# Moving block 0's u projections behind the last output product, with block 1's split z in the ring's place and new queue and step orders

## The chip, the cores and the metric

The kernel runs on the 8 cores of one Trainium2 chip (two dies of four cores), one program on all of them, without exchange between cores. The metric is the device time of the slowest core in microseconds: the median of the runs. One execution was also recorded by the hardware profiler on its slowest core.

## What is computed

One layer of a streaming encoder for a prompt of 1024 frames and a sample of 32 frames, width 1024, in float32:

```
h = x + 0.5 * rms(swiglu(rms(x, g), w_in[1024, 5632], w_out[2816, 1024]), g)      # FFN 1
z = rms(h, g);  proj = z @ w_in[1024, 3072] + b_in
u_ssm, u_pool, gates = proj[:512], proj[512:1024], sigmoid(proj[1024:])
v = B_bar(u_ssm) per group;  s = scan(a * s + v)        # 32 groups, 64 complex states, all time steps
y = gelu(Re(C s) + d * u_ssm);  y_ssm = glu(y @ w_glu[512, 2048])
y_pool = einsum(windowed_mean(u_pool) - u_pool, pool_w) * scale
h = h + rms((g_ssm * y_ssm + g_pool * y_pool) @ w_out[1024, 1024], g)
h = h + 0.5 * rms(swiglu(rms(h, g), w_in[1024, 5632], w_out[2816, 1024]), g)      # FFN 2
```

## The kernel before

**Tiling.** A core owns 17 chunks of 8 frames (N = 136 columns), and computes FFN 1 and the SSM's input u for 128 chunks (1024 columns) up to its own end, so that it can scan its states from the past by itself. Those columns lie in two blocks of 512: block 0 holds the later half with the owned columns, block 1 the earlier one. In this wide part every float32 product is made of three products of parts ("hi" and "lo", `three`, L380 to L386); ScalarE writes the hi part of a weight piece (`split_hi`, L374), VectorE the lo part (`split_lo`, L379).

**Stages, in TensorE's order.** (1) `pe_in`: 22 steps of FFN 1's first product. (2) `SECOND`, a list written out by hand: steps `late 0..10` (block 0's output product, all 8 tiles of the width), `low 0..10` and `high 0..10` (block 1's, four tiles at a time, banks C), each low or high step 24 matmuls of 512 columns; among them `stat`/`spread` (a norm's column sums through TensorE), and `ulate 0..3`, u of block 0, 24 such matmuls each. Behind `high 10` stand `pool 0..3` and `gate 0`, plain float32 products over the owned columns. (3) `uearly 0..3`, u of block 1: the first three go k by k as parts of z arrive (`pe_uearly`), the fourth follows with `stat 5` and `spread 5` in it. (4) `MIX_ORDER`: `gate 1..15`, and per group of eight SSM groups j the steps `states j` (PE), the scan (VectorE, `dve_states`), `ends j` (VectorE), `y j` (PE, then VectorE), `gelu j`. (5) the pool product, `glu`, `wout`, FFN 2 over the owned 136 columns.

**Weights of the wide part.** SyncE loads pieces of 512 KB in the order of `PIECES_A` into 4 raw slots; a load waits for the split of the piece four before. Split pieces go to a ring of 5 slots in `split_parts`; a split waits until the products of the piece five before are done. Four pieces, `mix 0..3` (u's weights), are loaded in steps `low 1..4` and have places of their own in `z_parts` behind word 8192.

**Norms.** `residual(b, i)`, i = 0..9, is VectorE's work on tile i of block b: scale the product's tile into `ta` (L621), add it to x (L625), and write the lo part of z two tiles behind (L493). ScalarE writes z's hi part (L489) and the square (L405) of each tile, GpSimd adds the squares up (L427). Block 0's tiles are spread over `low 4..10` by `LATE_TILES`, block 1's come in one go after `pool 3`. z of both blocks lies in the same place (`z2_hi`, `z2_lo`, words 0 to 8191 of `z_parts`).

**u and tables.** `dve_scale` (L990) and `act_bias` (L1007) write a tile of u, ScalarE stores it to `u_dram` (256 KB), and `sp_ur` (L1070) reads it back in the scan's layout into `raw_reg`: 8 transfers of 64 KB for two tiles and one block. `sp_table(j)` (L1058) loads 2 MB of SSM tables, 0 and 1 into `split_reg` after `high 10`. The owned weights (`sp_own`, L1403, 512 KB each) use 21 slots; units 0 to 4 (pool 0..3, gate 0) can be loaded early, units 5 to 10 wait for `uearly 2`, 11 to 20 for `uearly 3`. SyncE issues all of this in one order, and each wait holds what is behind it:

```python
            sp_own(sp, 3, 5)
            sp_table(sp, 0)
            sp_ur(sp, 0, 0)
            sp_ur(sp, 1, 0)
            sp_table(sp, 1)
            sp_own(sp, 5, 9)
            sp_ur(sp, 0, 1)
            sp_own(sp, 9, 11)
            sp_ur(sp, 1, 1)
            sp_table(sp, 2)
            sp_table(sp, 3)
            sp_own(sp, 11, 30)
```

Of the kernel before, what the change touches and what calls it, by code (L numbers as in the profile page):

```python
# [10 lines left out]
F32 = mybir.dt.float32  # L11
# [98 lines left out]
def words(text):  # L110
# [24 lines left out]
def blocks():  # L135

    begin, done, n = {}, {}, 0
    order = [(IN, h) for h in range(HT)] + SECOND + [("uearly", j) for j in range(4)]
# [40 lines left out]
def layer(nc, a, outs):  # L179
    y_out, state_out_, pool_out_ = outs  # L180
    ctx = ExitStack()
    with ctx:
# [52 lines left out]
        z2_hi, z2_lo = view(z_parts, 0, DT, BW), view(z_parts, 4096, DT, BW)  # L235
# [13 lines left out]
        def prep(*shape):  # L249
# [22 lines left out]
        table = [view(split_reg, 0, T_END), view(split_reg, 4096, T_END), view(acc_reg, 4096, T_END), view(x_reg, 4096, T_END)]  # L272
# [11 lines left out]
        y_own, merged = view(split_reg, 0, 4, N), view(split_reg, 544, DT, N)  # L284
        pool_part, glu_t = view(split_reg, 1632, DT, N), view(split_reg, 2720, 4, N)
# [3 lines left out]
                   + [(z_reg, 8192 + 1024 * i) for i in range(8)] + [(z_reg, 1024 * i) for i in range(8)])  # L289
# [24 lines left out]
        ur_loaded = [[sem(f"ur_loaded{pair}{b}") for b in range(NB)] for pair in range(2)]  # L314
# [170 lines left out]
        def z2_hi_part(act, b, m):  # L485
            act.wait_ge(h_done, DT * b + m + 1)
            if m == 0:
                act.wait_ge(pe_block, DONE["ulate", 3] if b else DONE[IN, HT - 1])
            nc.scalar.activation(z2_hi[:, m, :], xres[b][:, m, :], ACT.Copy, scale=vec(V_PREM + m)).then_inc(zhi_done, 1)  # L489

        def z2_lo_part(dve, b, m):
            dve.wait_ge(zhi_done, 16 + DT * b + m + 1)
            stt(z2_lo[:, m, :], xres[b][:, m, :], vec(V_PREM + m), z2_hi[:, m, :].bitcast(F32),  # L493
                ALU.mult, ALU.subtract).then_inc(z_ready, 1)
# [120 lines left out]
        def residual(dve, b, i):  # L615

            if i < DT:
# [3 lines left out]
                stt(ta[:, i % 2, :], acc[b][:, i, :], vec(V_POST1 + i), ROW[2 + 2 * b], ALU.mult, ALU.mult).then_inc(t_done, 1)  # L621
            if 1 <= i <= DT:
                dve.wait_ge(t_done, DT * b + i)
                x = xres[b][:, i - 1, :]
                stt(x, ta[:, (i - 1) % 2, :], 0.5, x, ALU.mult, ALU.add).then_inc(h_done, 1)  # L625
# [322 lines left out]
        def pe_uearly(pe, tiles, between):

            for k in range(DT):  # L950
                if 0 in tiles:
                    pe.wait_ge(z_ready, 16 + DT + k + 1)
                for j in tiles:
                    if k == 0:
                        mix_bank_free(pe, ("uearly", j))
# [906 lines left out]
```

## Time and profile before

| | |
|---|---|
| median of 3 runs | 1106.6 us (1105.39 to 1122.15) |
| profiled execution: device time | 1108.97 us |
| profiled execution: span of the slowest core | 1107.2 us |
| spans of the 8 cores | 1099.7 to 1107.2 us |
| TensorE busy | 1039.5 us, 94% of the span |
| VectorE, ScalarE, GpSimd busy | 487.9, 250.4, 118.6 us |
| read from and written to HBM | 137.42 and 23.43 MB |

The profiled execution lies 2.4 us above the median; its span leaves out 1.8 us of its device time. "PEclk" in the profile is the clock granted to TensorE as a share of 2.4 GHz (0.5 is 1.2 GHz). TensorE's busy time counts overlapping instructions once.

### The profile page before, as it was taken

How to read it: one execution, taken by the hardware profiler on the slowest of the kernel's cores; microseconds unless marked ns; L12 is line 12 of the kernel's file. 1: busy time of each engine (PE TensorE's matmuls, PEld its weight loads, DVE VectorE, ACT ScalarE, POOL GpSimd, SP SyncE). 2: the span in 40 equal slices, each digit the busy share in tenths (PEclk: the TensorE clock that was granted, in tenths of full speed). 3: DMA queues.
4: the chain of work that ended last, by engine and by line, in shares of the span. 5: the costliest groups of instructions: out<-in, count | busy, mean ns of one | idle time of the engine just before them, and what ended most of it. 6: DMA issues, size and time to landing. Idle time of an engine off the chain costs nothing.

```text
span 1107.2 us, 13652 instructions; the slowest of 8 cores (1099.7 to 1107.2 us)
## 1 busy us (share of the span) xinstructions
PE 1039.5 (94%) x5544; PEld 893.7 (81%) x5544; DVE 487.9 (44%) x828; ACT 250.4 (23%) x375; POOL 118.6 (11%) x231
## 2 busy tenths in 40 slices
PE   7999999999999999999999979899986695999997
PEld 5888888888888888888888858688866695999997
DVE  7432434534476663523232557723381682332202
ACT  6421111111111111112232345533242010220000
POOL 6300004700000000000000021210145000000000
PEclk9999999999999999999999989899988787999999
DMA  9152231232345656552564565434367967969930
GB/s 280 51 136 67 67 95 58 67 96 66 77 110 105 144 93 144 111 112 74 155 191 152 145 194 175 152 115 143 96 161 195 312 208 221 315 178 285 283 118 21
DMA packets 71214, 159.64 MB, mean 144 GB/s; under 512 B 19824, under 2 KB 29552, under 8 KB 70640
## 3 DMA queue, kind: packets, MB, share of 16 engines
q1 hardware_dynamic: 69424, 156.40, 50.9%
q10 hardware_dynamic: 1728, 2.38, 0.6%
q8 instruction: 44, 0.72, 0.3%
q14 instruction: 18, 0.15, 0.1%
HBM read 137.42 MB, written 23.43 MB: 145 GB/s over the span
## 4 chain that ended last, share of the span: by engine, by line
PE 84%; DVE 7%; DMA 4%; ACT 2%; SPq 1%; issue 1%; POOL 0%; ACTq 0%; POOLq 0%; DVEq 0%
PE bank L384 21%; PE bank L386 21%; PE bank L385 21%; PE bank L1360 7%; PE bank L1386 4%; PE bank L973 3%; DVE split_parts_sb L379 2%; PE bank L1270 2%; DMA z_own_sb<-w_own 2%; PE bank L1301 1%; DVE z_parts_sb L482 1%; DVE ta_sb L621 1%; DVE x_reg_sb L625 1%; SPq L1070 1%; ACT split_parts_sb L374 1%
## 5 line engine op out<-in xcount | busy, mean ns | idle before, releaser
L384 PE MATMUL bank<-z_parts_sb,split_parts_sb 128*128 128x512 f32 x704 | 276.4, 393 | 7.8 <-DVE z_parts_sb L482 5.7
L386 PE MATMUL bank<-z_parts_sb,split_parts_sb 128*128 128x512 f32 x704 | 274.7, 390 | 0.0
L385 PE MATMUL bank<-z_parts_sb,split_parts_sb 128*128 128x512 f32 x704 | 274.5, 390 | 0.0
L379 DVE TENSOR_TENSOR split_parts_sb<-raw_reg_sb,split_parts_sb 128x1024 fp32r<-128x1024 f32 x121 | 147.3, 1257 | 159.2 <-ACT split_parts_sb L374 157.9
L374 ACT ACTIVATE split_parts_sb<-raw_reg_sb 128x1024 fp32r<-128x1024 f32 x121 | 123.5, 1051 | 320.8 <-PE bank L386 308.6
L384 PEld LDWEIGHTS bank<-z_parts_sb,split_parts_sb 128*128 128x128 f32 x704 | 132.6, 188 | 39.6 <-DVE z_parts_sb L482 7.3
L386 PEld LDWEIGHTS bank<-z_parts_sb,split_parts_sb 128*128 128x128 f32 x704 | 132.4, 188 | 27.9
L385 PEld LDWEIGHTS bank<-z_parts_sb,split_parts_sb 128*128 128x128 f32 x704 | 132.6, 188 | 26.8
L384 PE MATMUL bank<-split_parts_sb 128*128 128x512 f32 x352 | 139.8, 397 | 11.7 <-DVE split_parts_sb L379 8.9
L386 PE MATMUL bank<-split_parts_sb 128*128 128x512 f32 x352 | 139.2, 395 | 0.0
L385 PE MATMUL bank<-split_parts_sb 128*128 128x512 f32 x352 | 139.1, 395 | 0.0
L384 PEld LDWEIGHTS bank<-split_parts_sb 128*128 128x128 f32 x352 | 67.5, 192 | 27.1 <-DVE split_parts_sb L379 10.0
L579 DVE TENSOR_TENSOR tb_sb<-bank,rstd_sb 128x512 f32<-128x512 f32 x44 | 30.4, 690 | 131.0 <-PE bank L386 130.6
L386 PEld LDWEIGHTS bank<-split_parts_sb 128*128 128x128 f32 x352 | 67.3, 191 | 14.4
L385 PEld LDWEIGHTS bank<-split_parts_sb 128*128 128x128 f32 x352 | 67.4, 192 | 14.2
L601 ACT ACTIVATE ta_sb<-ta_sb 128x512 f32<-128x512 f32 x44 | 27.5, 632 | 201.7 <-DVE ta_sb L574 201.7
L1360 PE MATMUL bank<-split_own_sb,z_own_sb 128*128 128x136 f32 x544 | 66.5, 284 | 3.7 <-ACT split_own_sb L1347 3.6
L1360 PEld LDWEIGHTS bank<-split_own_sb,z_own_sb 128*128 128x128 f32 x544 | 65.3, 194 | 4.6 <-issue 3.1
L574 DVE TENSOR_TENSOR ta_sb<-bank,rstd_sb 128x512 f32<-128x512 f32 x44 | 29.9, 688 | 85.1 <-PE bank L386 80.0
L427 POOL TENSOR_TENSOR ssum_sb<-ssum_sb,sq_sb 128x512 f32<-128x512 f32 x34 | 48.6, 1430 | 103.4 <-ACT sq_sb L405 101.1
L427 POOL TENSOR_TENSOR ssum_sb<-sq_sb 128x512 f32<-128x512 f32 x5 | 7.8, 1550 | 474.3 <-ACT sq_sb L405 474.3
L973 PE MATMUL bank<-acc_reg_sb,z_own_sb 128*128 128x136 f32 x240 | 37.1, 322 | 17.8 <-DMA z_own_sb<-w_own 16.5
(259 smaller groups left out, 956.9 us busy)
## 6 DMA issues: line engine op xcount, KB each, us to landing
raw_reg_sb<-w_prefix SPq DMA_DIRECT2D x92, 512.0 KB, 5.9
z_own_sb<-w_own SPq DMA_DIRECT2D x78, 512.0 KB, 5.6
raw_reg_sb<-hid_dram SPq DMA_DIRECT2D x33, 512.0 KB, 5.0
hid_dram<-hid_reg_sb SPq DMA_DIRECT2D x44, 256.0 KB, 2.5
tables_dram<-acc_reg_sb SPq DMA_DIRECT2D x12, 512.0 KB, 7.1
hid_reg_sb<-w_own SPq DMA_DIRECT2D x10, 512.0 KB, 6.2
split_own_sb<-w_own SPq DMA_DIRECT2D x10, 512.0 KB, 6.4
x_reg_sb<-x SPq DMA_DIRECT2D x8, 512.0 KB, 12.1
```

Source lines behind the costliest of these rows:

```text
L374: nc.scalar.activation(hi, w_raw[p.at % RAW_SLOTS], ACT.Copy).then_inc(w_hi_done, 1)
L379: tt(lo, w_raw[p.at % RAW_SLOTS], hi.bitcast(F32), ALU.subtract).then_inc(w_ready, 1)
L384: nc.tensor.matmul(out, lh, rh_, start=first, stop=False)
L385: nc.tensor.matmul(out, lh, rl, start=False, stop=False)
L386: return nc.tensor.matmul(out, ll, rh_, start=False, stop=last)
L427: nc.gpsimd.tensor_tensor(ssum[:, J % 2, :], sq[:, 0, :] if m == 1 else ssum[:, J % 2, :], sq[:, m % 2, :], ALU.add).then_inc(sum_done, 1)
L574: tt(ta[:, b, :], A[b][:, :], rstd[:, cols(b)], ALU.mult).then_inc(ta_done, 1)
L579: tt(tb[:, b, :], B[b][:, :], rstd[:, cols(b)], ALU.mult).then_inc(tb_done, 1)
L601: nc.scalar.activation(ta[:, b, :], ta[:, b, :], ACT.Silu).then_inc(silu_done, 1)
L973: mm = nc.tensor.matmul(out if what == "pool" else by_frame(out, OWN), own_w[u % OWN_SLOTS][:, k * P:(k + 1) * P], z, start=(k == 0), stop ...
L1360: mm = nc.tensor.matmul((A, B)[q][h % 2][:, 0:N], w[:, k * P:(k + 1) * P], z2[:, k, :], start=(k == 0), stop=(k == DT - 1))
L1386: mm = nc.tensor.matmul(O_BANK[m][:, 0:N], w[:, m * P:(m + 1) * P], hid2[:, h, :], start=(h == 0), stop=(h == HT - 1))
```

## The change

- `mix 0..3` are loaded and split in `high 6..9` instead of `low 1..4`.
- `ulate 0..3` leave the high steps and stand behind `high 10`, before the pool products, with `stat 4` and `spread 4` among them. `stat 2`/`spread 2` come two steps later, `stat 3`/`spread 3` after `high 6` and `high 7`. `gate 0` goes to `MIX_ORDER`.
- `LATE_TILES` gives one tile of block 0 to each of `low 6..10` and `high 0..4`; its evictions and squares are spread over `low 0..3`; block 1's squares 0 to 2 go to `high 8..10`. Scaling and bias of u and pool tiles are set between block 1's tiles.
- z of block 1 goes to words 0 to 8191 of `split_parts` (it waits for `high 10`); tables 0 and 1 go to `z_reg` (they wait for `ulate 3`); the owned weights' last 8 slots, `y_own`, `merged`, `pool_part` and `glu_t` change regions with them. `residual` uses `tb` for `ta`.
- All of u uses one function, `pe_u`; `uearly` is no longer fed k by k: it waits for all of block 1's z and stands behind `stat 5`.
- `sp_ur` takes one tile: 8 transfers of 32 KB for a tile and block, 64 in all for 32. Tables 1, 2 and 3 are issued ahead of the owned weights from unit 5.
- `MIX_ORDER` begins with `states 0`; `gate 6` and all later ones stand behind `states 3`, where `gate 11` and the later ones did.

```diff
-    plan += [(LOW, g, [("hid", (1, g)), ("half", (g, 0))] + ([("mix", g - 1)] if 1 <= g <= 4 else [])) for g in range(HG)]
-    plan += [(HIGH, g, [("hid", (1, g)), ("half", (g, 1))]) for g in range(HG)]
+    plan += [(LOW, g, [("hid", (1, g)), ("half", (g, 0))]) for g in range(HG)]
+    plan += [(HIGH, g, [("hid", (1, g)), ("half", (g, 1))] + ([("mix", g - 6)] if 6 <= g < 10 else [])) for g in range(HG)]
...
-    low 0, low 1, low 2, stat 2, low 3, spread 2, low 4, low 5, low 6, low 7, low 8, low 9, low 10,
-    high 0, high 1, stat 3, ulate 0, high 2, spread 3, ulate 1, high 3, ulate 2, high 4, high 5, ulate 3,
-    high 6, high 7, high 8, high 9, high 10,
-    pool 0, pool 1, pool 2, stat 4, pool 3, spread 4, gate 0""")
+    low 0, low 1, low 2, low 3, low 4, stat 2, low 5, spread 2, low 6, low 7, low 8, low 9, low 10,
+    high 0, high 1, high 2, high 3, high 4, high 5, high 6, stat 3, high 7, spread 3, high 8, high 9, high 10,
+    ulate 0, stat 4, ulate 1, spread 4, ulate 2, ulate 3, pool 0, pool 1, pool 2, pool 3, stat 5, uearly 0, spread 5,
+    uearly 1, uearly 2, uearly 3""")
...
-    gate 1, gate 2, gate 3, gate 4, gate 5, states 0, gate 6, ends 0, states 1, gate 7, gate 8, ends 1, y 0, states 2,
-    gelu 0, gate 9, gate 10, ends 2, y 1, states 3, gelu 1, gate 11, gate 12, ends 3, y 2, gate 13, gelu 2, gate 14,
-    y 3, gate 15, gelu 3""")
+    states 0, gate 0, gate 1, ends 0, states 1, gate 2, gate 3, y 0, ends 1, states 2, gelu 0, gate 4, gate 5, y 1,
+    ends 2, states 3, gelu 1, gate 6, gate 7, y 2, ends 3, gate 8, gelu 2, gate 9, y 3, gate 10, gelu 3, gate 11,
+    gate 12, gate 13, gate 14, gate 15""")
...
-        z2_hi, z2_lo = view(z_parts, 0, DT, BW), view(z_parts, 4096, DT, BW)
+        z2_hi, z2_lo = ([view(r, at, DT, BW) for r in (z_parts, split_parts)] for at in (0, 4096))
...
-                act.wait_ge(pe_block, DONE["ulate", 3] if b else DONE[IN, HT - 1])
+                act.wait_ge(pe_block, DONE[HIGH, HG - 1] if b else DONE[IN, HT - 1])
...
-        def pe_ulate(pe, j):
+        def pe_u(pe, what, j):
+            b = int(what == "uearly")
             p = MIX_PIECE[j]
             pe.wait_ge(w_ready, p.at + 1)
-            pe.wait_ge(z_ready, 16 + DT)
+            pe.wait_ge(z_ready, 16 + DT * (b + 1))
...
+        def sp_ur(sp, j, b):
+
+            sp.wait_ge(u_stored[j], 16 * (b + 1))
+            if not j and not b:
                 sp.wait_ge(w_ready, N_PIECES)
             chunks = slice(0, KB) if b else slice(KB, K)
+            src = u_dram[b, j].rearrange("(g c) t -> c g t", c=GC)
             for s in range(L):
+                sp.dma_start(ur[j][GC * s:GC * s + GC, :, chunks], src[:, :, s * KB:(s + 1) * KB]).then_inc(ur_loaded[j][b], 16)
...
             sp_own(sp, 3, 5)
-            sp_table(sp, 0)
             sp_ur(sp, 0, 0)
             sp_ur(sp, 1, 0)
+            sp_ur(sp, 2, 0)
+            sp_table(sp, 0)
+            sp_ur(sp, 3, 0)
             sp_table(sp, 1)
-            sp_own(sp, 5, 9)
+            sp_table(sp, 2)
             sp_ur(sp, 0, 1)
-            sp_own(sp, 9, 11)
+            sp_table(sp, 3)
             sp_ur(sp, 1, 1)
-            sp_table(sp, 2)
-            sp_table(sp, 3)
-            sp_own(sp, 11, 30)
+            sp_own(sp, 5, 11)
+            sp_ur(sp, 2, 1)
+            sp_own(sp, 11, 13)
+            sp_ur(sp, 3, 1)
+            sp_own(sp, 13, 30)
             sp_load_y(sp, 0, 2)
...
-        LATE_TILES = {4: (0, 1), 5: (2,), 6: (3,), 7: (4,), 8: (5, 6), 9: (7,), 10: (8, 9)}
+        LATE_TILES = {(LOW, 6 + i) if i < 5 else (HIGH, i - 5): i for i in range(DT + 2)}
...
-                if g == 0:
-                    for m in range(DT):
-                        square_out(act, 0, m)
+                if g < 4:
+                    square_out(act, 0, 2 * g)
+                    square_out(act, 0, 2 * g + 1)
...
+            between = {2: ("ulate", 2), 5: ("ulate", 3), 7: ("pool", 0), 9: ("pool", 1)}
             for i in range(DT + 2):
                 residual(dve, 1, i)
+                if i in between:
+                    dve_scale(dve, *between[i])
+            dve_scale(dve, "pool", 2)
             recip(dve, 5)
+            dve_scale(dve, "pool", 3)
```

## Rows read from the trace of the kernel before

**Rows 1.** The page: the span.
```profile
span 1107.2 us, 13652 instructions; the slowest of 8 cores (1099.7 to 1107.2 us)
```

**Rows 2.** Busy time by stretch: length, busy us of each engine (records), clock, DMA share, GB/s.
```profile
629.00:794.30 165.30, 152.30 (x660) 124.51 (x658) 83.44 (x89) 70.27 (x92) 23.60 (x18) 0.96 0.47 140
794.30:837.20 42.90, 38.78 (x203) 32.81 (x202) 24.39 (x32) 14.08 (x26) 22.95 (x41) 0.92 0.69 178
837.20:932.00 94.80, 64.01 (x520) 62.02 (x518) 50.95 (x141) 11.90 (x26) 10.11 (x40) 0.80 0.78 233
```

**Rows 3.** Waits of TensorE from 560 to 1000: for whom, total us, times, longest.
```profile
PE bank L973 <- DMA z_own_sb<-w_own: 16.5, 2, 9.2
PE bank L384 <- DVE split_parts_sb L379: 8.9, 2, 6.4
PE bank L384 <- DVE acc_reg_sb L605: 2.8, 1, 2.8
```

**Rows 4.** Timeline of ScalarE around the last late step: start, us, instruction, idle before.
```profile
618.56 2.96 ACT L374 ACTIVATE split_parts_sb<-raw_reg_sb 128x1024 fp32r<-128x1024 f32 x3 [7.92 <-PE bank L386]
629.44 2.01 ACT L374 ACTIVATE split_parts_sb<-raw_reg_sb 128x1024 fp32r<-128x1024 f32 x2 [7.92 <-PE bank L386]
```

**Rows 5.** Chain of work in order of time, one low step with a tile: start, us, what.
```profile
675.25 0.61 ACT sq_sb L405
...
676.85 2.60 DVE split_parts_sb L379 x2
...
681.38 0.61 ACT sq_sb L405
```

**Rows 6.** Chain of work, from the end of the high steps to u's bias.
```profile
794.33 6.20 PE bank L973 x48
...
837.15 0.91 PE bank L466 x8
...
838.71 0.70 DVE ta_sb L990
839.44 0.73 ACT x_reg_sb L1007
```

**Rows 7.** Timeline of VectorE: block 1's first tile, a slow addition, the last parts of z.
```profile
805.05 1.41 DVE L621 SCALAR_TENSOR_TENSOR ta_sb<-acc_reg_sb,vecs_sb,std_sb 128x512 f32<-128x512 f32 x2 [1.20 <-ACT std_sb L472]
...
812.65 1.76 DVE L625 SCALAR_TENSOR_TENSOR x_reg_sb<-ta_sb,x_reg_sb 128x512 f32<-128x512 f32 x1
...
825.60 1.62 DVE L493 SCALAR_TENSOR_TENSOR z_parts_sb<-x_reg_sb,vecs_sb,z_parts_sb 128x512 fp32r<-128x512 f32 x2
```

**Rows 8.** Timeline of GpSimd: the last four sums of block 1's squares.
```profile
793.76 5.51 POOL L427 TENSOR_TENSOR ssum_sb<-ssum_sb,sq_sb 128x512 f32<-128x512 f32 x4 [63.79 <-ACT sq_sb L405]
```

**Rows 9.** Timeline of VectorE: the first scan instruction of states 2 and of states 3.
```profile
886.80 0.68 DVE L1097 TENSOR_TENSOR tb_sb<-state_cols_sb,mask_sb 128x512 f32<-128x512 f32 x1
...
898.11 0.68 DVE L1097 TENSOR_TENSOR tb_sb<-state_cols_sb,mask_sb 128x512 f32<-128x512 f32 x1
```

**Rows 10.** Chain of work: states 2, two gates, the start of y 3, y's store, glu's start.
```profile
884.85 1.90 PE bank L1087 x32
886.75 3.90 PE bank L973 x32
...
912.50 0.43 PE bank L1157 x4
...
918.91 6.23 DMA y_dram<-tb_sb
...
932.05 18.08 PE bank L1270 x128
```

**Rows 11.** Timeline of SyncE: reads of block 0's u, of block 1's, and ten owned weights.
```profile
795.75 16.79 SPq L1070 DMA_DIRECT2D raw_reg_sb<-u_dram  x16
...
843.44 4.08 SPq L1070 DMA_DIRECT2D raw_reg_sb<-u_dram  x8
...
856.92 14.89 SPq L1403 DMA_DIRECT2D z_own_sb<-w_own  x10
```

More of the change, by code:

```diff
@@ L137, in blocks @@
     begin, done, n = {}, {}, 0
-    order = [(IN, h) for h in range(HT)] + SECOND + [("uearly", j) for j in range(4)]
+    order = [(IN, h) for h in range(HT)] + SECOND
     order += [x for x in MIX_ORDER if x[0] == "gate"] + OWN_UNITS[AT["poolw", 0]:]
@@ L288, in layer @@
         slot_at = ([(hid_reg, 0), (hid_reg, 1024), (more_reg, 0), (split_reg, 8192), (split_reg, 9216)]
-                   + [(z_reg, 8192 + 1024 * i) for i in range(8)] + [(z_reg, 1024 * i) for i in range(8)])
+                   + [(z_reg, 8192 + 1024 * i) for i in range(8)] + [(split_reg, 1024 * i) for i in range(8)])
         own_w = [view(r, at, UNIT) for r, at in slot_at]
@@ L313, in layer @@
         u_stored = [sem(f"u_stored{j}") for j in range(4)]
-        ur_loaded = [[sem(f"ur_loaded{pair}{b}") for b in range(NB)] for pair in range(2)]
+        ur_loaded = [[sem(f"ur_loaded{j}{b}") for b in range(NB)] for j in range(4)]
         table_loaded = [sem(f"table_loaded{j}") for j in range(4)]
@@ L624, in residual @@
                 x = xres[b][:, i - 1, :]
-                stt(x, ta[:, (i - 1) % 2, :], 0.5, x, ALU.mult, ALU.add).then_inc(h_done, 1)
+                stt(x, tb[:, (i - 1) % 2, :], 0.5, x, ALU.mult, ALU.add).then_inc(h_done, 1)
             if i >= 2:
@@ L937, in mix_bank_free @@
                 pe.wait_ge(m_scaled, SCALED_AT[before] + 1)
-        def pe_ulate(pe, j):
+        def pe_u(pe, what, j):
+            b = int(what == "uearly")
             p = MIX_PIECE[j]
             pe.wait_ge(w_ready, p.at + 1)
-            pe.wait_ge(z_ready, 16 + DT)
-            mix_bank_free(pe, ("ulate", j))
+            pe.wait_ge(z_ready, 16 + DT * (b + 1))
+            mix_bank_free(pe, (what, j))
             for k in range(DT):
-                mm = three(mix_bank(("ulate", j))[:, :], tile_of(p, k), (z2_hi[:, k, :], z2_lo[:, k, :]), k == 0, k == DT - 1)
+                mm = three(mix_bank((what, j))[:, :], tile_of(p, k), (z2_hi[b][:, k, :], z2_lo[b][:, k, :]), k == 0, k == DT - 1)
             mm.then_inc(pe_block, 1)
[L948 to L955, printed above, removed]
-                    mm = three(C[j][:, :], tile_of(MIX_PIECE[j], k), (z2_hi[:, k, :], z2_lo[:, k, :]), k == 0, k == DT - 1)
-                    if k == DT - 1:
-                        mm.then_inc(pe_block, 1)
-                for step, J in between.get(k, ()):
-                    step(pe, J)
         def pe_own(pe, what, i):
@@ L1050, in sp_table @@
             if j < 2:
-                sp.wait_ge(pe_block, DONE[HIGH, HG - 1])
+                sp.wait_ge(pe_block, DONE["ulate", 3])
             if j == 2:
@@ L1557, in _ @@
                 square_h(act, 1, m)
+                if m in between:
+                    act_bias(act, *between[m])
+            act_bias(act, "pool", 2)
             root(act, 5)
+            act_bias(act, "pool", 3)
             row(act, 5)
@@ L1561, in _ @@
                 act_bias(act, "uearly", j)
-            act_bias(act, "gate", 0)
             for kind, i in MIX_ORDER:
@@ L1619, in _ @@
                 dve_splits(dve, STEP[LOW, g])
-                if g == 0:
-                    for m in range(4, DT):
+                if g < 2:
+                    for m in range(4 + 2 * g, 6 + 2 * g):
                         dve_evict(dve, 0, m)
-                if g == 3:
+                if g == 5:
                     recip(dve, 2)
-                if g == 4:
+                if g == 6:
                     dve.wait_ge(row_done, 3)
-                for i in LATE_TILES.get(g, ()):
-                    residual(dve, 0, i)
+                if (LOW, g) in LATE_TILES:
+                    residual(dve, 0, LATE_TILES[LOW, g])
             for g in range(HG):
@@ L1655, in _ @@
                 dve_scale(dve, "uearly", j)
-            dve_scale(dve, "gate", 0)
             dve.wait_ge(side_loaded, 80)
@@ L1697, in _ @@
                     spread(pe, i)
-                elif kind == "ulate":
-                    pe_ulate(pe, i)
+                elif kind in ("ulate", "uearly"):
+                    pe_u(pe, kind, i)
                 else:
                     pe_own(pe, kind, i)
-            pe_uearly(pe, (0, 1, 2), {})
-            pe_uearly(pe, (3,), {4: [(stat, 5)], 7: [(spread, 5)]})
             for kind, i in MIX_ORDER:
```

71 lines of the change are left out of this document (32 added, 39 removed).

## The prediction, made before the changed kernel was timed

> **What bounds the kernel now.** I read the page first: the span [rows 1] is nearly all TensorE's. Then the busy times by stretch [rows 2], which show where it is not: 13.0 us idle in the 165.3 of the low and high steps, 4.1 in the 42.9 of block 1's norm and u, 30.8 in the 94.8 between u and glu. The clock column adds to this: 0.96, 0.92, 0.80. Before 629 and behind 932 the change touches nothing. Then the waits [rows 3]: 8.9 us on splits, 2.8 on evictions, 16.5 on owned weights. Last the chain and the timelines of single engines [rows 4 to 11], for what is late behind what.
>
> **Low and high steps.** `late 10` ends at 629.44, when ScalarE's split is released; 48 matmuls take 629.44 - 618.56 = 10.88 us at full clock [rows 4], so 24 take 5.44. The stretch to 794.33 [rows 6] is 164.9 us and holds 22 steps and 4 ulate, 26 x 5.44 = 141.4, and two stat/spread pairs at 2 x 0.91 [rows 6], 3.6: 145.0. So 19.9 us are lost: 13.0 idle, the rest at the lower clock (4% of 165 is 6.6).
> - The 6.4 us stall [rows 3] is ScalarE's eight squares of block 0, each held by a GpSimd sum of 5.51 / 4 = 1.4 us [rows 8], ahead of the next split. Two squares per step hold it for 1.4 us, and a step lasts 5.44. The stall goes, 6.4, and so do the waits for loads behind it (three pieces per step with an empty lead, about 1.4 of the 13.0). The same three pieces come in `high 6..9`, but there with a lead of about 3 us: nothing.
> - Tiles: a step with one tile costs the splitting engines 681.38 - 675.25 = 6.13 us [rows 5], a loop: ScalarE's square, its split, VectorE's two splits 2.60, its tile and x, then z's hi part and the next square. That is 0.69 more than TensorE's 5.44. A split is written about 3 us ahead of its use (5.44 less the 2.4 from its release to the end of VectorE's part), so four steps (`low 7..10`, 2.8) use that lead up and don't stall. At `high 0` VectorE still has the last low step's tile ahead of the evictions: its loop began at 5.44 + 3 x 6.13 = 23.8 us behind `low 6`, its evictions come at 29.5, and TensorE is done at 5 x 5.44 = 27.2 and starts at 30.3. That wait, 3.1, stands in place of before's 2.8, and gives the lead back for `high 1..4`. The other 2.5 us of the wait on splits go.
> - The lower clock follows a stall. One of 3.1 us is left of three: I take 2 of the 6.6 us.
>
> New: 22 x 5.44 + 3.6 + 3.1 + 2.0 = 128.4, and before without the moved ulate (21.8) 143.1. **Gain 14.7.** Bounds: 19 (no stall left) and 7 (the 6.13 loop and the sums beside it cost a stall again).
>
> **From `high 10` to the end of u.** Before, 794.33 to 837.15 [rows 6], 42.8 us. New, counted from `high 10`'s end: ulate 0 to 5.4. The last sum ends at 5.0, as before (793.76 + 5.51 = 799.27) [rows 8], so stat 4 isn't late: 6.3. ulate 1 to 11.8, spread 4 to 12.7. ScalarE has ulate 1's bias in front of the row (VectorE 0.7, ScalarE 0.7 [rows 6], the store's issue 0.4), so VectorE begins block 1's tiles at about 14.6. They took 805.05 to 827.22, 22.2 us [rows 7], with six operations of 1.7 instead of 0.65 (one shown) while GpSimd adds. Between them now stand two scalings of 0.7 and two of about 0.3: the end is at 38.7, the last sum 1.2 later at 39.9, stat 5 to 40.8. TensorE has ulate 2 and 3 (to 23.6) and four pool products at 6.20 / 3 = 2.07 [rows 6], so it idles some 8 us in that time, most of it at pool 3 (its bank waits for pool 0's scaling, behind tile 7) and at stat 5. Then uearly 0, spread 5, uearly 1 to 3: 4 x 5.44 + 0.9 = 22.7, to 63.5. As they no longer start k by k they may start at the lower clock; before, 36 records took 3 us more than at full clock behind a gap of 2.9 us, so I add 3: 66.5. Less the moved 21.8: 44.7. **Loss 1.9.** Bounds: a gain of 2 (no slow start, tiles at 0.65 per operation part of the time) and a loss of 6. The cover of the tiles is ulate 2 and 3; without it 10.9 us more would lie open.
>
> **From u to glu.** Before 932.05 - 837.15 = 94.9 us [rows 6, 10], with 16.5 of it waits for owned weights [rows 3], which SyncE issues behind two sets of u reads and tables 2 and 3. New: tables and block 0's reads are early, and the first thing is `states 0`. From uearly 3's end: scaling and `states 0` 0.9 + 1.9 [rows 6, 10] = 2.9. VectorE's scan part of group 0 is the period 898.11 - 886.80 = 11.31 [rows 9] less y's part and one gelu (1.6) and less the first operation of 0.6, done ahead: 9.3, so 12.2. Three periods of 11.31: 46.1, when `ends 3` is done. TensorE keeps up: per period states 1.9, two gates 3.9 [rows 10], y 3.6 are 9.4. From the start of y 3's matmuls (912.0, one product of 0.5 ahead of the one shown) to its store 918.91 - 912.0 = 6.9, from the store to glu 932.05 - 918.91 = 13.1 [rows 10]: 66.1. TensorE has gates 10 to 15 and the pool product under it, 6 x 1.95 + 2.1 behind y 3 at 50: 64, and some of it at the lower clock, as it will have waited about 4 us before y 3; I take 67.5. **Gain 27.4.** Bounds: 31 (store and load at their faster times) and 20.
>
> The reads of u are on that path, if late: before, eight of 64 KB took SyncE 4.08 us, ten weights 14.89 [rows 11]. I give eight of 32 KB the same 4.1, as issuing bounds them. uearly 0 is stored at about 54; then follow tile 0's read 4.1, table 3 (2 MB, as four weights) 6.0, tile 1's read 4.1, six weights 8.9, tile 2's 4.1, two weights 3.0, tile 3's 4.1. Counted from uearly 3's end at 66.5, tile 2 is issued by 15 and tile 3 by 22, and they are needed at 21 and 33; gate 1's weights come at 3 to 6, needed at 5. With some 3 us to land that costs nothing, on a cover of 3 us for tile 2.
>
> glu's 18.08 us [rows 10] hold about 3 at the lower clock behind a wait of 11 us; that wait shrinks to 2 to 4. I take 1.5 of it.
>
> **Sum.** 14.7 - 1.9 + 27.4 + 1.5 = 41.7 us. Of the profiled span of 1107.2 that leaves 1065.5, a device time of 1067.3; the profiled execution lay 2.4 above the median, so of the median 1106.6 it leaves 1064.9. I predict 1065.
>
> **Rivals.**
> - *The small reads bound the scan.* Their number doubles to 64, each half as large. Sixteen of 64 KB took 16.79 us beside table 0 [rows 11], 1.05 each; if those of 32 KB behind table 3 cost that too, tiles 1 and 2 cost 8.4 instead of 4.1, tile 2 comes 8.6 us later, the cover of 3 is used, and with tile 0's read late as well 7 to 8 are left: 1072. For: the queues are full 78% of that stretch [rows 2], and every read is in SyncE's order. Against: without a table beside them eight took 0.51 each [rows 11], and the new ones carry half. The Trainium skill (DMA: Bandwidth & Descriptors, Rules for kernel authors) speaks against the change here: it asks to coalesce, and says that under 64 KB one pays mostly overhead. Going by it, this rival would be the likelier case; no row has a read of 32 KB of this form.
> - *The tile loop isn't covered.* Ten steps in a row hold a tile, with GpSimd's sums beside the splits; if the lead of 3 us isn't there, each of eight pays 0.69, 5.5 in all, and a second fall of the clock 2: 1072.
> - *Slower: the clock stays low.* Place: from stat 5 to glu, where TensorE now works in pieces between VectorE's. Price: work at 1.2 instead of 2.4 GHz doubles: 22.7 of u (3 counted) and 16 gates 31.2, states and y 22, pool 2.1. That is 20 + 55, less the some 9 us that TensorE waits anyway: 66, the time 1131. It decides from 42 us on, when nearly two thirds of that work run low. Against: with 30.8 us idle the clock was still 0.80 there [rows 2], and 13.0 in the low and high steps cost 6.6.
> - *Gates don't gain.* That the weights come no earlier than before: they still wait for uearly 2. But ten gates now stand behind y products that the scan holds up, so it costs only if gate 1 is late, 1 us or so; it is inside the bounds.
>
> **Chances.** The forecast 0.60, the small reads 0.18, the tile loop 0.10, both of these together with a slow tail (1080 to 1090) 0.05, the low clock 0.04, better than forecast by the upper bounds (about 1054) 0.03. The range runs from 1055 to 1081: the forecast's own bounds, and both single rivals with their spread. Over 2% (22 us, below 1084.5) is about what a measurement of this kernel tells from no change: faster 0.91, within 2% 0.05, slower 0.04.
>
> **What would show it.** In the profile after: no wait of TensorE above 4 us between `late 10` and `high 10`, that stretch 128 us (130 or more with two stalls: the loop); from `high 10` to the end of uearly 3 66 us, with idle time at pool 3 and stat 5; `states 0` 3 us behind it; the first scan operations of groups 1 to 3 11.3 apart, with no wait for `raw_reg` or `z_own`; glu 67 us behind uearly 3. If `states 2` or `states 3` waits for a read of u, the small reads are right; if the clock column shows 0.6 or less from stat 5 to glu, the low clock. The prediction is wrong if VectorE's periods grow, or if the wait moves on to FFN 2's weights, which I take as unchanged.

## The result, and the profile after

| | before | changed |
|---|---|---|
| first comparison: median, runs | 1114.4 us, 4 runs (lowest 1105.4) | 1076.4 us, 4 runs (1075.7 to 1079.0) |
| ratio of the times | | 0.9728, 95% interval 0.9700 to 0.9756 |
| profiled execution: span | 1107.2 us | 1074.6 us (8 cores: 1065.9 to 1074.6) |
| TensorE busy | 1039.5 us, 94% | 1033.8 us, 96% |

Predicted were 1065 us and a range of 1055 to 1081. The kernel is faster by 2.7%, and 11 us slower than forecast. In some executions, whatever the kernel, some cores show a lower clock from about glu's start on: ratios and times given as a range leave those executions out, and where that hit every timed run of a kernel, only the stretches of its trace ahead of glu are used below.

The busy time by stretch (columns as in [rows 2]) of the same three stretches: low and high steps, `high 10` to the end of `uearly 3` ("the end of u" below), and from there to glu.

```profile
628.30:756.70 128.40, 125.49 (x561) 103.59 (x560) 78.94 (x85) 67.15 (x88) 25.49 (x18) 0.99 0.61 172
756.70:820.70 64.00, 57.92 (x289) 49.38 (x287) 28.29 (x39) 19.45 (x34) 33.43 (x80) 0.97 0.53 162
820.70:901.20 80.50, 67.40 (x529) 65.71 (x528) 48.77 (x138) 9.25 (x22) 0.00 (x0) 0.81 0.84 252
```

| stretch | before | changed | gain | predicted |
|---|---|---|---|---|
| up to the end of `late 10` | 629.4 | 628.4 | 1.1 | 0 |
| low and high steps, less the moved ulate | 143.1 | 128.4 | 14.7 | 14.7 |
| `high 10` to the end of u, less the moved ulate | 42.8 | 42.2 | 0.6 | -1.9 |
| end of u to glu | 94.9 | 80.5 | 14.4 | 27.4 |
| glu to the end | 175.2 | 173.4 | 1.8 | 1.5 |

In all 32.6 of the 41.7 us: one line missed, by 13.0, and the others together were 3.9 better. The missing 9.1 make 11.4 in the medians, since the profiled execution of before lay 2.4 above its median and this one on it. TensorE idles 13.1 of the 80.5 us there, and its clock is no better than before. What it waits for, over the same time as [rows 3]:

```profile
PE bank L960 <- DMA z_own_sb<-w_own: 7.3, 1, 7.3
PE bank L960 <- DVE ta_sb L977: 5.5, 2, 4.6
...
PE bank L1071 <- DMA raw_reg_sb<-u_dram: 3.2, 1, 3.2
PE bank L1254 <- DMA z_own_sb<-y_dram: 2.7, 1, 2.7
PE bank L384 <- DVE acc_reg_sb L605: 2.6, 1, 2.6
```

The 8.9 us on splits are gone and the weights' 16.5 [rows 3] are down to 7.3, but not to nothing. (L960 is the line of the gate and pool products that was L973 before, L1071 that of `states`, L1254 glu's.) Of the 5.5, 4.6 are the idle time at pool 3 that the prediction put there. The chain of waits (start, us, what) tells how the 7.3 and the 3.2 hang together:

```profile
806.54 10.69 DMA u_dram<-x_reg_sb
817.25 0.32 SPq L1055
...
821.14 0.36 SPq L1045
...
827.40 9.07 DMA z_own_sb<-w_own
...
836.51 3.95 PE bank L960 x16
840.46 1.90 PE bank L1071 x32
```

`uearly 0`'s u, 256 KB, takes 10.7 us to land. Behind it SyncE holds, in its order, the read of tile 0, table 3, the read of tile 1 and only then the gates' weights: issued at 827.4, 6.7 us behind the end of u, landed at 836.5. `states 1` stands behind gate 1, so the scan's second group begins late. On VectorE, the first scan instruction of the first three of the four groups:

```profile
821.88 0.69 DVE L1081 TENSOR_TENSOR tb_sb<-state_cols_sb,mask_sb 128x512 f32<-128x512 f32 x1
843.29 0.69 DVE L1081 TENSOR_TENSOR tb_sb<-state_cols_sb,mask_sb 128x512 f32<-128x512 f32 x1 [0.21 <-DVE rpost_sb L1123]
854.38 0.69 DVE L1081 TENSOR_TENSOR tb_sb<-state_cols_sb,mask_sb 128x512 f32<-128x512 f32 x1 [0.21 <-DVE rpost_sb L1123]
```

The distance from the second to the third is 11.1 us, as predicted from 11.31 in [rows 9]; from the first to the second it is 21.4, and those 10 us are most of what is missing. Why the store was late shows when its landing is set beside that of table 2, which SyncE had issued at 799.56 (DMA issues of that moment: KB each, us to landing):

```profile
acc_reg_sb<-tables_dram SPq DMA_DIRECT2D x1, 2048.0 KB, 17.5
```

799.56 + 17.5 = 817.1, and the store, issued 7 us later on another engine's queue, landed at 817.2. The two tables, 4 MB, were issued at 799.03 and 799.56, because they stood behind the read of block 0's tile 3. The rest is in the tail, here in the chain from y 3 to glu:

```profile
882.86 3.83 PE bank L960 x16
...
886.71 0.31 DVE ta_sb L977
...
887.69 0.31 DVE tb_sb L1163
...
888.02 6.82 DMA y_dram<-tb_sb
...
898.21 2.90 DMA z_own_sb<-y_dram
...
901.25 16.73 PE bank L1254 x128
```

Gate 10's scaling (886.71) stands on VectorE ahead of gelu 3's last step (887.69), and gate 10's product ran at half clock (granted clock 0.50), 3.83 us. So y 3's store comes 9.5 us behind the start of y 3 instead of the 6.9 taken over from before.

**The eight cores differ.** The span is that of the slowest core, and the delay is not the same on all. From the timelines of all cores, for each kernel's profiled execution, in us:

```
kernel                  second scan     y 3's last        end of uearly 3 to glu   uearly 0's
                        group behind    product           mean of 8 cores          store: us
                        uearly 3's end  to glu            (least to most)          to land
changed                 12.3 .. 22.7    17.2 .. 18.9      73.2 (68.8 .. 80.4)      2.8 .. 10.7
changed (e0)            12.2 .. 21.9    17.0 .. 19.4      72.0 (67.0 .. 76.6)      2.0 .. 9.8
changed (e10)           12.2 .. 21.8    17.5 .. 19.6      72.2 (67.8 .. 79.0)      2.0 .. 8.7
e1  tables early        12.2 .. 14.3    17.0 .. 20.9      69.4 (66.4 .. 72.8)      2.0 .. 3.9
e2  weights first       12.2 .. 15.1    18.0 .. 22.3      70.7 (67.4 .. 74.2)      2.0 .. 10.0
e3  both                12.2 .. 12.3    19.1 .. 22.4      71.0 (68.9 .. 72.7)      2.0 .. 4.5
e9  both, again         12.2 .. 12.3    18.4 .. 21.3      70.3 (69.1 .. 71.9)      2.0 .. 4.7
e4  both, reads halved  12.2 .. 15.6    18.9 .. 22.8      76.0 (72.1 .. 81.5)      2.0 .. 5.2
e6  both, gelu 3 first  12.2 .. 12.3    18.3 .. 23.3      70.0 (67.7 .. 72.6)      2.0 .. 4.5
e8  y's two edits only  12.2 .. 20.7    13.1 .. 14.8      67.3 (62.6 .. 72.4)      2.0 .. 9.1
e7  all edits           12.2 .. 12.3    13.1 .. 15.4      64.3 (62.5 .. 67.9)      2.0 .. 4.2
```

In the 24 core traces of the changed kernel the store and the scan go together: on the six cores where it landed within 3.8 us the second group began 12.2 to 12.3 us behind u, and on the eight where it took 7.7 us or more, 18.3 to 22.7. On the ten between (4.5 to 7.4 us) it began at 12.2 to 17.9, so the store isn't all. What the second group loses passes on: from its start to y 3's end all kernels of the table but e4 take about 38 us (37.6 to 38.4 in the mean of their cores).

### The profile page after: what moved, and what is told of

It reads as the page before. It is cut to its first block, busy times and chain, and to the rows that moved or that the text cites. A ratio compares the mean times of both kernels' runs of the same rounds, so it can differ in the third digit from the quotient of the medians.

```text
span 1074.6 us, 13684 instructions; the slowest of 8 cores (1065.9 to 1074.6 us)
## 1 busy us (share of the span) xinstructions
PE 1033.8 (96%) x5544; PEld 890.8 (83%) x5544; DVE 484.9 (45%) x828; ACT 249.9 (23%) x375; POOL 120.7 (11%) x231
## 3 DMA queue, kind: packets, MB, share of 16 engines
q1 hardware_dynamic: 69936, 156.40, 49.8%
## 4 chain that ended last, share of the span: by engine, by line
PE 85%; DVE 6%; DMA 4%; ACT 2%; SPq 1%; issue 1%; POOL 0%; ACTq 0%; POOLq 0%; DVEq 0%
PE bank L384 22%; PE bank L386 21%; PE bank L385 21%; PE bank L1344 8%; PE bank L1370 4%; PE bank L960 3%; PE bank L1254 2%; DVE split_parts_sb L379 1%; PE bank L1285 1%; DVE z_parts_sb L482 1%; DMA u_dram<-x_reg_sb 1%; DMA z_own_sb<-w_own 1%; SPq L1055 1%; PE bank L1071 1%; DVE x_reg_sb L625 1%
## 5 line engine op out<-in xcount | busy, mean ns | idle before, releaser
L384 PE MATMUL bank<-split_parts_sb 128*128 128x512 f32 x352 | 138.0, 392 | 2.6 <-DVE acc_reg_sb L605 2.6
L385 PE MATMUL bank<-split_parts_sb 128*128 128x512 f32 x352 | 137.7, 391 | 0.0
L386 PE MATMUL bank<-split_parts_sb 128*128 128x512 f32 x352 | 137.6, 391 | 0.0
L384 PEld LDWEIGHTS bank<-split_parts_sb 128*128 128x128 f32 x352 | 66.5, 189 | 16.6 <-issue 3.0
L386 PEld LDWEIGHTS bank<-split_parts_sb 128*128 128x128 f32 x352 | 66.5, 189 | 14.0
L385 PEld LDWEIGHTS bank<-split_parts_sb 128*128 128x128 f32 x352 | 66.4, 189 | 13.8
L1344 PE MATMUL bank<-z_own_sb,split_own_sb 128*128 128x136 f32 x352 | 44.3, 286 | 3.5 <-ACT z_own_sb L1331 3.4
L1344 PEld LDWEIGHTS bank<-z_own_sb,split_own_sb 128*128 128x128 f32 x352 | 42.8, 195 | 4.5 <-issue 3.1
L584 DVE TENSOR_TENSOR hid_reg_sb<-tb_sb,ta_sb 128x512 f32<-128x512 f32 x44 | 30.5, 693 | 5.7
## 6 DMA issues: line engine op xcount, KB each, us to landing
x_reg_sb<-x SPq DMA_DIRECT2D x8, 512.0 KB, 12.3
```

Source lines behind the costliest of these rows:

```text
L384: nc.tensor.matmul(out, lh, rh_, start=first, stop=False)
L385: nc.tensor.matmul(out, lh, rl, start=False, stop=False)
L386: return nc.tensor.matmul(out, ll, rh_, start=False, stop=last)
L584: tt(hid_out[n % HID_SLOTS], tb[:, b, :], ta[:, b, :], ALU.mult).then_inc(h_mul, 1)
L1344: mm = nc.tensor.matmul((A, B)[q][h % 2][:, 0:N], w[:, k * P:(k + 1) * P], z2[:, k, :], start=(k == 0), stop=(k == DT - 1))
```

## The experiments

**Theories.** A: `uearly 0`'s store lands late beside tables 1 and 2, and SyncE's order passes the delay on. C: table 3 and two reads ahead of gate 1's weights do the rest. B, the rival on record: the small reads of u bound the scan.

**The changed kernel again (e0, e10).**

> The changed kernel again, as the point from which the other runs are read. 1076 us, ratio to before 0.973. Theory A (the store of uearly 0 lands beside tables 1 and 2): that store takes 10 us to land again, against 2 before, and the slowest core waits about 3 us at states 0 and 7 us at gate 1. Theory B (the small reads bound the scan) expects the same time.

> The changed kernel itself, to stand beside the next three. 1074 to 1077 us; the distance from uearly 3's end to glu 68 to 80 us by core, the second scan group 12.2 to 22.7 us behind uearly 3.

1074.9 us (median of 4) beside the first set of runs, 1078.3 (median of 5) beside the last. The slowest core's wait for owned weights was 8.0 and 8.6 us. The result stands.

**e1: tables first.**

```diff
             sp_table(sp, 0)
-            sp_ur(sp, 3, 0)
             sp_table(sp, 1)
             sp_table(sp, 2)
+            sp_ur(sp, 3, 0)
             sp_ur(sp, 0, 1)
```

> Only SyncE's order: tables 1 and 2 are issued right behind table 0, ahead of the read of block 0's tile 3, instead of behind it. Theory A: their 4 MB are through by 797 to 803, the store of uearly 0 (issued at 806.5) lands in 2 to 4 us instead of 10.7, the read of tile 0 starts 7 us earlier and with it all behind it; the waits at states 0 (3.2) and gate 1 (7.3) go: 1066 to 1068. Theory B (64 reads of 32 KB are too many): their number and size are as before, so 1074 to 1076. Theory C (gate 1's weights are late because table 3's 2 MB and two reads stand ahead of them): table 3 stays ahead, about half of the wait stays, 1071.

Table 2 was now issued at 791.84 (core 4, the slowest), landed 18.2 us later, at 810.1, and the store, issued at 812.31, took 2.0 us:

```profile
u_dram<-x_reg_sb ACTq DMA_DIRECT2D x1, 256.0 KB, 2.0
```

The second scan group came 12.2 to 14.3 us behind u on all cores, the longest wait for gate 1's weights was 3.3 us, the wait for u at most 1.4. With one comparable run, 1073.2 us, its time settles nothing. The tables now delay another store: that of `ulate 3`, 5.3 to 9.3 us in the changed kernel, took 10.7 to 13.4, and cost nothing, as its read is needed much later. A is shown as a cause: the second group, late by 4.1 us in the mean of the changed kernel's 24 core traces and by up to 10.5, is now late by 1.1 and up to 2.1.

**e2: gates' weights ahead of table 3.**

```diff
             sp_ur(sp, 0, 1)
-            sp_table(sp, 3)
+            sp_own(sp, 5, 7)
             sp_ur(sp, 1, 1)
-            sp_own(sp, 5, 11)
+            sp_own(sp, 7, 11)
             sp_ur(sp, 2, 1)
             sp_own(sp, 11, 13)
+            sp_table(sp, 3)
```

> Only SyncE's order: behind the read of tile 0 come two owned weights, then the read of tile 1, four weights, the read of tile 2, two weights, and only then table 3 and the read of tile 3. Tables 1 and 2 stay where they are. Theory A: the store of uearly 0 still takes 10 us and states 0 still waits 3 us, gate 1's wait of 7.3 shrinks to under 1: 1069 to 1070. Theory C: all of the gain lies here, the time is that of the version with both edits. Theory B: 1074 to 1076.

No core waited for a gate's weights any more, and the waits for u, up to 4.4 us in all on a core, stayed: the store still landed in up to 10.0 us. So C is shown as a cause as well, and by the lateness of the second group it is no smaller than A: here it is 0.7 us in the mean and at most 2.9. Either edit alone takes most of the delay out, since the two follow each other on one path: the late store makes SyncE issue gate 1's weights late, and table 3 and the reads ahead of them make them land late. No share of the delay belongs to one of them alone.

**e3 and e9: both.**

> Both orders: tables 1 and 2 behind table 0, and weights ahead of table 3. Theory A: no wait at states 0 or gate 1, the scan begins 3 us behind uearly 3's end and glu 67 to 70 behind it: 1065 to 1067, no more than 1 us better than the early tables alone. Theory C: clearly better than those, by 4. Theory B: 1073 or more.

> Both reorderings of the loads and nothing else (tables 0 to 2 ahead of block 0's last read; weights of gates 1 to 6 ahead of table 3). By its first trace the scan is on time on every core (12.2, 23.3, 34.7) but y 3's store lands in 7 to 10 us, as six owned weights (3 MB) are now issued just ahead of it: glu 69 to 73 us behind uearly 3. So of the up to 10 us that the scan gains most goes back in the store: 1072 to 1075, 1 to 3 us below the changed kernel. Rival: if the loads' order were all, 1065.

The scan was on time on all 16 cores traced, 12.2 to 12.3, 23.3 to 23.4 and 34.6 to 34.7 us behind u, just the 12.2 and the periods of the prediction. Yet glu came 70 to 71 us behind u instead of 67.5, only 1 to 3 us ahead of the changed kernel's mean. e2, e3 and e9 have no time to compare. The chain of e3 on core 0 shows one place where the gain went:

```profile
878.85 8.54 DMA y_dram<-tb_sb
887.45 0.33 SPq L1181
...
895.27 9.84 PE bank L1254 x57
```

y 3's store now took 8.5 us. Six owned weights (3 MB) were issued in the 3.5 us ahead of it, and the last two took 10.5 us to land. It looks like A at the next place, but the store is only a part of it. Over the eight cores its mean is 7.1 us in e3 and 8.1 in e9, against 6.8 to 7.4 in the changed kernel's three traces; from its landing to glu, which is the read of y, the mean is 8.9 and 7.3 us against 6.7 to 7.0. In e2 the store was even quicker (5.1) and the read slower (11.0). The weights that come early now stand about y 3's store and read, and cost some 2 us there in the one or the other.

**e6: and gelu 3 ahead of gate 10.**

```diff
-    ends 2, states 3, gelu 1, gate 6, gate 7, y 2, ends 3, gate 8, gelu 2, gate 9, y 3, gate 10, gelu 3, gate 11,
+    ends 2, states 3, gelu 1, gate 6, gate 7, y 2, ends 3, gate 8, gelu 2, gate 9, y 3, gelu 3, gate 10, gate 11,
```

> Both reorderings of the loads (tables 0 to 2 ahead of block 0's last read; the weights of gates 1 to 6 ahead of table 3), and gelu 3 ahead of gate 10's scaling and bias. Theory A and C (the late store and table 3 ahead of gate 1's weights hold the scan): with both orders the scan's four groups begin 12.2, 23.3 and 34.7 us behind uearly 3 on every core, instead of up to 21.9, 33.0 and 44.3, and glu begins about 71 us behind it. The new part: y 3's store is issued 2.3 us behind y 3's last product instead of 4.5 to 5, since gate 10's product (1.9 to 3.8 us) no longer stands ahead of it: 2 us off the distance from y 3's end to glu, from about 20 to 18. If instead the store's landing sets the end because of the weights that are issued just ahead of it, the store only lands later by what it was issued earlier, and the distance stays 20.

The store went out 2.3 to 2.7 us behind y 3's last product (two cores) and landed in 2.5 to 5.5 us, but glu came no sooner. The chain of core 7 (the slowest) no longer runs over the store:

```profile
881.92 0.71 SPq L1387
...
883.39 0.60 SPq L1181
...
887.11 3.17 SPq L1181
...
891.34 6.14 DMA z_own_sb<-y_dram
...
897.62 10.47 PE bank L1254 x67
```

The read of y stands in SyncE's order behind owned weights 34 and 35, whose slots gates 9 and 10 free; then single reads of 17 KB took up to 3.2 us to issue and 6.1 to land beside those weights. So the forecast of 18 us from y 3's end to glu missed: it stayed at 20.2 in the mean (18.3 to 23.3). That is the number of the expectation's rival, by another reason: what held it was not the store's landing but the weights ahead of the read. Time 1074.1, ratio 0.9675 (0.9638 to 0.9711).

**e7: and the read of y ahead of those weights.**

```diff
             sp_load_y(sp, 0, 2)
-            sp_own(sp, 30, 36)
             sp_load_y(sp, 2, 4)
+            sp_own(sp, 30, 36)
```

> As the kernel with both orders of loads and gelu 3 ahead of gate 10, and in addition the read of y 2 and 3 stands ahead of the owned weights of units 30 to 35 (3 MB), which were issued 2 us ahead of y 3's store. Theory: a store of 68 KB lands late because of the weights in flight. Then it lands in about 2 us instead of 7 to 8.5, the wait of TensorE for y_dram (3 to 9 us) is gone, and glu begins 14 to 15 us behind y 3's end, as soon as the gates and the pool product are done: 64 to 66 us behind uearly 3, the time some 5 us below the kernel with both orders. wout's weights then come about 10 us later and are needed 18 us behind glu's start: no wait. Rival (a store's landing is slow of itself, or slow because of the reads of y): it still takes 5 us or more and glu stays at 69 or later.

The store's landing, and the chain to glu, both of core 0, the slowest:

```profile
y_dram<-tb_sb ACTq DMA_DIRECT2D x1, 68.0 KB, 2.1
```

```profile
877.18 11.21 PE bank L960 x96
888.39 1.85 PE bank L1241 x16
890.25 14.83 PE bank L1254 x128
```

The store takes 2.1 us, and in the chain glu follows the last gates and the pool product without a wait. Mean distance 64.3. **1063.7 us** (1061.9 to 1065.3), ratio 0.9587 (0.9556 to 0.9617): 10.4 us below e6, timed in the same set, and 11 to 15 us below the changed kernel's medians, timed in others.

**e8: y's two edits alone.**

> The changed kernel with the tail's two edits alone: the reads of y 2 and 3 ahead of owned weights 30 to 35, and gelu 3 ahead of gate 10. The order of tables, reads of u and gates' weights is unchanged, so the scan is late by 0 to 10 us, by core (theory A with C). glu then begins 13 to 15 us behind y 3's end (60 us on the slowest core): 73 to 75 us behind uearly 3 on the slowest core, 63 to 65 on a core without a late weight. Time 1069 to 1072. If the tail were the whole of the missing time: 1064, as with all edits.

1068.6 to 1070.9 us, against 1075.7 to 1078.3 of the changed kernel on the same chip: 7 us. Behind y 3 it is as fast as e7 on every core (13.1 to 14.8), while the scan is late by up to 8.5 us. So the tail gave 7 us. The loads' order gave some 6 more once the tail was mended (e7 against e8, on two chips; on the slowest core glu came 67.9 instead of 72.4 us behind u), but ahead of that, with gelu 3 moved too, only 2 to 3 by the mean distance to glu (e6, 70.0 against 72.0 to 73.2).

**e4: the reads of u halved once more.** e3 with 16 reads of 16 KB for each tile of block 1.

```diff
             for s in range(L):
-                sp.dma_start(ur[j][GC * s:GC * s + GC, :, chunks], src[:, :, s * KB:(s + 1) * KB]).then_inc(...)
+                for g in ((0, 4), (4, 8)) if b else ((0, 8),):
+                    sp.dma_start(ur[j][GC * s:GC * s + GC, g[0]:g[1], chunks], src[:, g[0]:g[1], s * KB:(s + 1) * KB]).then_inc(...)
...
-                pe.wait_ge(ur_loaded[j][b], 16 * L)
+                pe.wait_ge(ur_loaded[j][b], 16 * L * (1 + b))
```

> As the kernel with both orders of loads, but each read of block 1's u is split in two of 16 KB: 16 instead of 8 per tile, the same bytes. If a read costs by the issue (about 0.5 us each), tile 0's read takes SyncE 8 instead of 4.1 us, states 0 begins 4 us later than 0.9 us behind uearly 3, the scan's first groups follow by 3 to 4, and later tiles too if 16 issues and two weights no longer fit into a period of 11.3 us (they do: 8 + 1.2): glu 3 to 4 us later, about 74 to 75 us behind uearly 3. That would be the mechanism of the rival that small reads bound the scan, at twice its size. If reads cost by their bytes: no change, 71 us. My forecast: the first.

TensorE's wait for u on the slowest core, and the reads of tiles 1 to 3 on SyncE:

```profile
PE bank L1073 <- DMA raw_reg_sb<-u_dram: 10.8, 3, 5.1
```

```profile
822.73 8.26 SPq L1056 DMA_DIRECT2D raw_reg_sb<-u_dram  x16
...
833.03 9.77 SPq L1056 DMA_DIRECT2D raw_reg_sb<-u_dram  x16
...
844.26 10.24 SPq L1056 DMA_DIRECT2D raw_reg_sb<-u_dram  x16
```

The same bytes cost twice the issues, 0.52 to 0.64 us each, and the distance to glu grew by 5 us (mean 76.0 against 70.3 and 71.0); the time was 1080.0 us (1076.8 to 1081.6). The rival's mechanism is real. But my place for it was wrong: tile 0's read is covered by `uearly 1` to `3` (states 0 still began 0.9 us behind u on most cores), and the waits come at `states 1` to `3`, where 10 us of reads and the weights no longer fit the period. At 32 KB, as the change has them, eight took 3.8 us with little beside them and up to 7.3 beside weights, and in e7 the longest wait for u on any core is 0.3 us: the number of reads does not bound the changed kernel.

**e5: all eight squares and the evictions back in `low 0`.**

```diff
-                if g < 4:
-                    square_out(act, 0, 2 * g)
-                    square_out(act, 0, 2 * g + 1)
+                if g == 0:
+                    for m in range(DT):
+                        square_out(act, 0, m)
...
-                if g < 2:
-                    for m in range(4 + 2 * g, 6 + 2 * g):
+                if g == 0:
+                    for m in range(4, DT):
```

> The changed kernel with one part undone: all eight squares of block 0, and the evictions of its tiles, stand in low 0 again instead of two per step in low 0 to 3. If the squares behind GpSimd's sums made the stall of 6.4 us before, it comes back in low 1: a wait for splits of about 5 to 6 us, and the low and high steps take 133 to 135 us instead of 128.4 (the wait and some low clock behind it). All behind it shifts by that. If the stall was made by the three weight pieces per step (which stay moved), the stretch stays at 128 to 129. The former: time 1080 to 1082; the latter: 1075.

Waits in the low and high steps, and the busy time over them:

```profile
PE bank L384 <- DVE split_parts_sb L379: 5.3, 1, 5.3
PE bank L384 <- DVE acc_reg_sb L605: 2.6, 1, 2.6
```

```profile
629.10:766.50 137.40, 128.47 (x561) 105.54 (x560) 79.81 (x85) 67.43 (x88) 23.41 (x18) 0.96 0.62 161
```

The stall is back. The edit moves evictions as well as squares; which of them held the split, ScalarE's timeline tells:

```profile
641.36 0.63 ACT L405 ACTIVATE sq_sb<-acc_reg_sb 128x512 f32<-128x512 f32 x1 [0.78 <-POOL ssum_sb L427]
641.90 3.88 ACT L374 ACTIVATE split_parts_sb<-raw_reg_sb 128x1024 fp32r<-128x1024 f32 x4
```

VectorE's evictions were over at 636.1, and the splits begin behind the eighth square: the squares, each held by GpSimd's sum, had made the stall. The steps took 136.9 us (mean of 8 cores) against 128.4, 8.5 more for a wait of 5.3: most of the rest goes with the clock, 0.96 instead of 0.99. I had forecast 5 to 7, and 1080 to 1082; it took 1087.0.

**e11: e7 without a tile in `low 10`.**

```diff
-        LATE_TILES = {(LOW, 6 + i) if i < 5 else (HIGH, i - 5): i for i in range(DT + 2)}
+        LATE_TILES = {(LOW, 6 + i) if i < 4 else (HIGH, i - 4): i for i in range(DT + 2)}
```

> The kernel with all edits, and in addition block 0's tiles stand in low 6 to 9 and high 0 to 5 instead of low 6 to 10 and high 0 to 4, so that VectorE has no tile between low 10's splits and the evictions at high 0. If the wait of 2.6 us at high 0 is that tile, as the prediction says, it is gone (below 0.5 us), and the low and high steps take 125 to 126 us instead of 128.4; the lead that it gave back is then missing in high 1 to 5, whose loop of 6.13 us against 5.44 costs up to 5 x 0.69 = 3.4 less what is left of the lead: a wait for splits of 0 to 2 us. Net 1 to 3 us below the kernel with all edits, 1061 to 1063. If the wait is of another cause: it stays.

Waits on core 1, up to `stat 5`:

```profile
PE bank L466 <- DVE small_sb L461: 1.6, 1, 1.6
PE bank L384 <- DVE acc_reg_sb L605: 0.7, 1, 0.7
```

The wait at `high 0` fell from 2.6 to 0.7 on all cores, so it was that tile. No wait for splits came back, but `stat 3`, now one step behind the last tile, made the wait for its reciprocal 1.4 to 3.1 us instead of 0.4 to 2.6. The steps took 127.5 us (mean) against e7's 128.9: 1.4 instead of 2 to 3. Its one comparable run took 1061.3 us, e7's 1061.9 to 1065.3 on another chip: whether it is faster stays open.

## Why the prediction was right and where it failed

- **Low and high steps: 14.7 predicted, 14.7 found.** One wait at `high 0` of 2.6 (3.1 predicted), none on splits, with ten steps in a row that hold a tile. e5 shows that the squares made the old stall, e11 that the tile in `low 10` makes the new wait. That the lead takes up the 0.69 us of each such step was not tried by itself; no trace but e5's has a wait for a split.
- **From `high 10` to u's end: 64.0 instead of 66.5.** TensorE idled 6.1 us instead of some 8: 4.6 at pool 3, as said, 0.9 at pool 2 and 0.6 at `stat 5`. The 3 us for a start of `uearly 0` at the lower clock did not come on this core; in the changed kernel's 24 core traces the stretch took 63.9 to 64.2 on fifteen and 66.2 to 67.7 on nine. So that term is real, but not on every core: from 797 to 803, where it starts in the first trace, the granted clock was 0.50 on core 0 (67.7 us) and 1.00 on core 3.
- **From u to glu: the failed step, 80.5 us instead of 67.5.** It is the paragraph on the reads, which has `uearly 0` "stored at about 54", gives everything behind it "some 3 us to land" and ends with "that costs nothing". The store was issued at 49.8 us behind `high 10`, earlier than said, but landed at 60.5: I gave it the 2 us of the trace before (2.0 to 2.1 on all its cores) and did not ask what would be in flight. The edit itself put 4 MB there, since tables 1 and 2 now stand behind the read of block 0's last tile. Tile 0's read, which I placed at 12 us ahead of u's end, went out 3.5 ahead, and gate 1's weights, which I had at 3 to 6 us behind it, landed at 15.7. Two terms were too small there. By the prediction's sum the weights' issue begins 1.7 us behind the end of u; it began at 6.7, as the store was late. And they took 9.1 us to land instead of 3, beside table 3, which I had counted as 6.0 us of issuing (it took 0.4) and not as bytes in flight. Cost: 10 us on the slowest core, 4 in the mean. The lower bound of 20 for this gain, for which the prediction names no case, did not hold: it was 14.4.
- **The tail: 9.5 instead of 6.9** from y 3 to its store. I took the distance from before, where gate 15's scaling and not a product at half clock stood there. From y 3's end to the store's issue it was 3.3 us on all cores before, and is 3.3 on 11 of the changed kernel's 24 core traces and 4.4 to 5.2 on the others. And the 13.1 from the store to glu was right only because it carried over 6.2 us of landing that were themselves avoidable (2.1 in e7).
- **The arithmetic without these two** holds: with the store's and the weights' places mended (e3, e9) every scan group is where the prediction had it, and with the tail mended too the kernel takes 1063.7, next to the 1065 predicted. That the two meet so closely is partly luck, since glu then comes 62.5 to 67.9 us behind u, and not 67.5. One slip in the sum had no effect: 11.31 less 1.6 and 0.6 is 9.1, not 9.3, and the second group began at the 12.2 written.
- **Rivals.** The small reads: not the cause (e7), though twice as many would be (e4). The place of the loss was this rival's, its mechanism not. The tile loop: covered. The low clock from `stat 5` to glu: 0.81 on the slowest core, as 0.80 before, not 0.5. The gates: gate 1's weights late by 7 us cost not "1 us or so" but all of it, because `states 1` stands behind gate 1. That the time lies inside the range is luck: what moved it is not among the reasons that the range was made from. glu's wait for y fell from 10.9 to 2.7 us, within the 2 to 4 forecast.

The Trainium skill (DMA: Bandwidth & Descriptors, Rules for kernel authors) asks to coalesce transfers below 64 KB. e4 agrees on the cost, 5 us for 32 more issues. Another rule of the page bears on the late landings (Queues, rings and completion order): the semaphore update of a transfer lands only after every earlier write of the same DMA engine, across its queues. The trace agrees for `uearly 0`'s store: 817.2 against 817.1 for the last table in the changed kernel, never ahead of a table still in flight on any of the 72 core traces that have one, and 2.0 us where nothing older was under way (e1). But a store does not always cost all that is left of the transfers issued before it. y 0's store, issued at 861.66 in the changed kernel, landed at 869.3, ahead of seven weight loads that SyncE had issued before it and that landed at 869.4 to 878.3. The last two of those loads and the store:

```profile
z_own_sb<-w_own SPq DMA_DIRECT2D x2, 512.0 KB, 18.8
y_dram<-tb_sb ACTq DMA_DIRECT2D x1, 68.0 KB, 7.6
```

How much of the older transfers a store waits for stays open, as does whether it is the update alone or the data that waits.

## What to carry to other kernels

Before a dependent round trip through HBM (store, read back, product) ask what will be in flight when its store is issued, on every queue: megabytes issued in the few us before it cost it up to 8 us here. Put bulk loads well ahead of the store or behind the read, and put the weights of the first product behind it ahead of bulk that is needed later. A mended wait can be given back at the next such place, so mend in pairs and look at the distance on all cores, not on the slowest alone.

## Not expected of the hardware

- A store of 256 KB took from 2.0 to 14.1 us (e6), one of 68 KB from 1.6 to 9.8 (e3); with nothing older under way it was 2.0 to 2.2 and 1.6.
- The cores of one execution differed by 8 us in that landing (2.8 to 10.7), and in their low and high steps by 4 (127.3 to 131.2).
- A read of 17 KB or 32 KB cost SyncE 0.4 to 0.5 us to issue with the queues calm, 0.9 beside weights, and single ones over 3 us.
- Behind one stall of 5.3 us TensorE was busy 3.0 us longer than in the changed kernel, with as many records (561), 128.5 instead of 125.5 us; the granted clock was 1.00 ahead of the stall and 0.95 in the 56 us behind it (e5).
